# A two-layer hybrid encoder trunk: the order of the weight splits on GpSimd, of the gate products on TensorE, and the shift of the norm

### Which function is being tuned?

```python
for l in range(DEPTH):                                   # DEPTH = 2
    mod = (cond @ w_ada[l] + b_ada[l])[:, None, :]
    sh1, sc1, g1, sh2, sc2, g2 = jnp.split(mod, 6, axis=-1)
    h = rmsnorm(x, norm1_g[l]) * (1.0 + sc1) + sh1
    x = x + g1 * hybrid_mixer(h, ...)
    h = rmsnorm(x, norm2_g[l]) * (1.0 + sc2) + sh2
    x = x + g2 * peer_ffn(h, ...)

def hybrid_mixer(h, ...):
    (a_q, a_k, a_v, m_cq, m_ckv, m_kr, f_q, f_k, f_v, f_f, gate_cols) = jnp.split(h @ w_in, cuts, axis=-1)
    ...                        # o_a: sliding window, o_b: latent, o_c: forgetting attention
    gates = jax.nn.sigmoid(gate_cols + b_gate).reshape(bsz, seq, N_BRANCH, D_MODEL)
    y = gates[:, :, 0] * (branches[0] @ w_branch[0])
    for i in range(1, N_BRANCH):
        y = y + gates[:, :, i] * (branches[i] @ w_branch[i])
    return y @ w_out
```

### What does the change do?

- GpSimd splits the third gate tile (i = 2) of a step no longer at the end of the step before but at the start of its own step; in swa behind the query tile, and for the first step of mla in the stage mla.
- In the last step of mla, GpSimd splits tile i of the first fox step as gate i is done, instead of two tiles behind all gates and one in the stage fox.
- TensorE makes the first half of a slot's gate products behind the scores as before, the second half behind the transposes.
- The norms: ScalarE writes the rounded high part only; VectorE adds the shift within the subtraction that makes the low part.

```diff
--- before.py
+++ after.py
@@ -877,12 +877,16 @@
                     if u < len(units):
                         scores(u)
                     if stage in GATE_WORK:
-                        for i, k in gate_products(stage, u):
+                        ahead = gate_products(stage, u)
+                        for i, k in ahead[:len(ahead) // 2]:
                             gate_product(stage, layer, step, i, k, bool(beside))
                     if 2 <= u <= len(units) + 1:
                         turn(u - 2)
                         if stage == "swa":
                             release(stage, layer, step, u - 2)
+                    if stage in GATE_WORK:
+                        for i, k in ahead[len(ahead) // 2:]:
+                            gate_product(stage, layer, step, i, k, bool(beside))
                     if u >= 3:
                         output(u - 3)
                     for part in [p for after, p in beside if after == u]:
@@ -1162,9 +1166,8 @@
                 for k in range(KT):
                     act.wait_ge(stream_scaled.sem, stream_scaled.at(stage, layer, 0, k + 1))
                     shift = modT[:, b + k:b + k + 1]
-                    fn((hH if stage == "norm1" else h_parts[0])[:, k, :], hT[:, k, :], ACT.Identity, bias=shift)
-                    last = fn(hT[:, k, :], hT[:, k, :], ACT.Identity, bias=shift)
-                    last.then_inc(h_hi_done, 1)
+                    fn((hH if stage == "norm1" else h_parts[0])[:, k, :], hT[:, k, :], ACT.Identity, bias=shift
+                       ).then_inc(h_hi_done, 1)
                 leave(act)
 
             def square(stage, layer, step, n, parts, slot):
@@ -1501,8 +1504,10 @@
                             pool.sem_inc(held, 1)
                             nc.gpsimd.dma_start(z_dram[:, ds((step * STEP_GATES + (first + i)) * T, T)], mixT[:, i % 2, :]
                                                 ).then_inc(z_stored[i].sem, 16)
-                            if more:
+                            if more and i < 2:
                                 split_gate(where, step + 1, i)
+                            if where == "mla" and not more:
+                                split_tile("fox", 0, i)
 
                     if stage == "norm1":
                         for i in range(STEP_GATES):
@@ -1512,23 +1517,24 @@
                         for n in range(1, 7):
                             split_tile("shared", 0, n)
                     if stage == "swa":
-                        for i in range(STEP_GATES):
+                        for i in range(2):
                             split_gate("swa", 0, i)
                         with pool.Fori(0, PAIRS - 1) as step:
                             split_tile("swa", step, 0)
+                            split_gate("swa", step, 2)
                             pass_gates("swa", step, 0, True)
 
                         pool.sem_inc(tile_high.sem, 1)
                         pool.sem_inc(tile_split.sem, 1)
+                        split_gate("swa", PAIRS - 1, 2)
                         pass_gates("swa", PAIRS - 1, 0, True)
                     if stage == "mla":
                         with pool.Fori(0, PAIRS - 1) as step:
+                            split_gate("mla", step, 2)
                             pass_gates("mla", step, PAIRS * STEP_GATES, True)
+                        split_gate("mla", PAIRS - 1, 2)
                         pass_gates("mla", PAIRS - 1, PAIRS * STEP_GATES, False)
-                        for n in range(2):
-                            split_tile("fox", 0, n)
                     if stage == "fox":
-                        split_tile("fox", 0, 2)
                         with pool.Fori(1, PAIRS) as step:
                             for n in range(3):
                                 split_tile("fox", step, n)
@@ -1621,14 +1627,14 @@
                     for k in range(KT):
                         dve.wait_ge(h_hi_done, layer * (2 * KT) + (k + 1))
                         dve.sem_inc(held, 1)
-                        tt(hL[:, k, :], hT[:, k, :], hH[:, k, :].bitcast(F32), ALU.subtract)
+                        stt(hL[:, k, :], hT[:, k, :], modT[:, k:k + 1], hH[:, k, :].bitcast(F32), ALU.add, ALU.subtract)
                 else:
                     for k in range(KT):
 
                         dve.wait_ge(h_hi_done, layer * (2 * KT) + (KT + k + 1))
                         dve.sem_inc(held, 1)
-                        tt(h_parts[1][:, k, :], hT[:, k, :], h_parts[0][:, k, :].bitcast(F32), ALU.subtract
-                           ).then_inc(h_lo_done, 1)
+                        stt(h_parts[1][:, k, :], hT[:, k, :], modT[:, 3 * KT + k:3 * KT + k + 1], h_parts[0][:, k, :].bitcast(F32),
+                            ALU.add, ALU.subtract).then_inc(h_lo_done, 1)
                 leave(dve)
 
             def gain_and_rms(stage, layer, step, u):
```

### Where does the old version spend its time?

How to read it: one execution, slowest core, us unless ns; L and a number is a source line. 1 busy time by engine, 2 the same in 40 slices (tenths; PEclk the granted TensorE clock), 3 DMA queues, 4 the chain that set the end, 5 groups by cost and what they waited for, 6 DMA issues and landing times.

```text
span 4204.0 us, 61993 instructions
## 1 busy us (share of the span) xinstructions
PE 3787.5 (90%) x18366; PEld 3080.8 (73%) x18366; DVE 2675.1 (64%) x5116; ACT 1523.2 (36%) x2444; POOL 1555.2 (37%) x1068
## 2 busy tenths in 40 slices
PE   4777989989999999999957788898899999999998
PEld 3554665479999998888835446653899999988887
DVE  4453334156899868888744433331478998688886
ACT  3224433143444443333332243431334444433332
POOL 2331230045876662222123322300458766622221
PEclk8898989999999999999978989999999999999999
DMA  4341112234779899999633311122347799999995
GB/s 177 120 155 40 63 49 89 83 113 146 247 261 390 343 385 377 356 351 352 228 137 138 137 48 58 53 95 78 118 146 253 280 376 357 388 367 350 356 352 216
DMA packets 340966, 906.72 MB, mean 216 GB/s; under 512 B 28704, under 2 KB 160032, under 8 KB 337312
## 3 DMA queue, kind: packets, MB, share of 16 engines
q1 hardware_dynamic: 215824, 495.33, 33.5%
q0 software_dynamic: 84480, 306.22, 19.6%
q10 hardware_dynamic: 40464, 102.78, 6.3%
HBM read 788.87 MB, written 115.34 MB: 215 GB/s over the span
## 4 chain that ended last, share of the span: by engine, by line
PE 63%; DVE 16%; issue 10%; DMA 3%; POOL 3%; ACT 3%; POOLq 1%; DVEq 0%; ACTq 0%; SPq 0%; PEldq 0%
PE bank L712 16%; PE bank L714 15%; PE bank L713 15%; PE bank L723 8%; DVE arena L2045 3%; PE bank L872 2%; PE bank L843 2%; DVE gathered_rows L1954 2%; DVE arena L2051 2%; DVE arena L1994 1%; PE bank L786 1%; POOL u_lo L1541 1%; DMA W<-stream 1%; PE banks4and L858 1%; DVE arena L1991 1%
## 5 line engine op out<-in xcount | busy, mean ns | idle before, releaser
L1541 POOL TENSOR_TENSOR u_lo<-W,u_hi 128x1024 fp32r<-128x1024 f32 x272 | 689.6, 2537 | 831.9 <-ACT u_hi L1323 829.8
L712 PE MATMUL bank<-h_hi,u_hi 128*128 128x384 f32 (+1 forms) x2176 | 758.5, 349 | 48.9 <-POOL u_lo L1541 48.9
L713 PE MATMUL bank<-h_lo,u_hi 128*128 128x384 f32 (+1 forms) x2176 | 739.3, 340 | 0.0
L714 PE MATMUL bank<-h_hi,u_lo 128*128 128x384 f32 (+1 forms) x2176 | 738.9, 340 | 0.0
L712 PE MATMUL bank<-u_hi,a_hi 128*128 128x512 f32 x1536 | 598.4, 390 | 5.7 <-issue 5.7
L713 PE MATMUL bank<-u_lo,a_hi 128*128 128x512 f32 x1536 | 598.2, 389 | 0.0
L714 PE MATMUL bank<-u_hi,a_lo 128*128 128x512 f32 x1536 | 598.0, 389 | 0.0
L1406 ACT ACTIVATE u_hi<-W 128x1024 fp32r<-128x1024 f32 x256 | 271.7, 1061 | 650.4 <-PE bank L714 624.0
L712 PEld LDWEIGHTS bank<-h_hi,u_hi 128*128 128x128 f32 x2176 | 412.8, 190 | 60.1 <-issue 38.5
L2091 DVE TENSOR_TENSOR u_lo<-W,u_hi 128x1024 fp32r<-128x1024 f32 x256 | 313.5, 1224 | 164.0 <-ACT u_hi L1406 163.8
L713 PEld LDWEIGHTS bank<-h_lo,u_hi 128*128 128x128 f32 x2176 | 412.5, 190 | 5.5
(11 more groups left out here) (210 smaller groups left out, 6336.5 us busy)
## 6 DMA issues: line engine op xcount, KB each, us to landing
W<-tab_u SPq DMA_DIRECT2D x256, 512.0 KB, 4.3
W<-tab_v SPq DMA_DIRECT2D x256, 512.0 KB, 6.2
W<-stream SPq DMA_DIRECT2D x206, 512.0 KB, 4.6
act_scratch<-act_out ACTq DMA_DIRECT2D x256, 192.0 KB, 4.3
route_scratch<-arena ACTq DMA_DIRECT2D x24, 2048.0 KB, 11.5
act_in<-act_scratch SPq DMA_DIRECT2D x64, 768.0 KB, 6.7
g_cur<-route_scratch SPq DMA_DIRECT2D x64, 768.0 KB, 10.7
gate_raw<-gate_tiles POOLq DMA_DIRECT2D x48, 512.0 KB, 3.7
```

Of the source, the lines that this page charges most:

```text
L712: mm(out, w[0], a[0], start=first, stop=False)
L713: mm(out, w[0], a[1], start=False, stop=False)
L714: return mm(out, w[1], a[0], start=False, stop=last)
L1541: nc.gpsimd.tensor_tensor(u_parts[1][:, b, :], raw, u_parts[0][:, b, :].bitcast(F32), ALU.subtract).then_inc(col_lo.sem, 1)
```

### How fast was the old version?

| | us |
|---|---|
| median of 3 runs | 4214.59 |
| the profiled execution, its own time | 4205.63 |
| its span in the profile | 4204.0 |
| TensorE (PE) busy | 3787.5 (90%) |
| VectorE (DVE) busy | 2675.1 (64%) |
| GpSimd (POOL) busy | 1555.2 (37%) |
| ScalarE (ACT) busy | 1523.2 (36%) |

### What did the forecast say?

The prediction took TensorE to set the end in the token mixer, idle at borders while GpSimd splits weight tiles. About 64 us of gains and 5 us of new waits gave 4214.6 - 64 + 5 = 4156 us, between 4132 and 4184.

### Did it help?

Run time went down by 1.0%.

| | before | after |
|---|---|---|
| median | 4212.77 us (5 runs, 4202.56 to 4216.42) | 4165.66 us (5 runs, 4160.05 to 4175.71) |
| span in the profile | 4204.0 us | 4159.4 us |

The ratio is 0.9895, 95% interval [0.9873, 0.9917]: 47 us less by the medians, 44.6 us by the two spans. The forecast was 4156 us, between 4132 and 4184.

What follows compares the result with a forecast made beforehand.

Steps and rivals of the forecast that it cites:

- The query tile is ready 7.7 us earlier at four borders, 31 us: Window attention borders: query tile split done near 175.2, not 182.95, 7.7 us earlier, two times in each layer; 31 us.
- The third gate leaves the entry of the latent attention, 13 us: Entry of the latent attention: the third gate's load and split leave GpSimd's way, about 6.5 us each; 13 us.
- One tile split instead of two ahead of the forgetting attention, 7 us: Entry of the forgetting attention: one split of 3.5 us left behind the last gate instead of two; 7 us in all.
- Half-clock time given back, 12 us: TensorE after the gaps: shorter gaps give back most half-clock loss at four window borders, a little elsewhere; 12 us.
- The norms, 1 us: Norms: ScalarE loses eight activations, VectorE is then the chain with eight scalings and eight subtractions; perhaps 1 us gained.
- Spreading the gate products costs 5 us: Token mixer: spread gate products bring transposes nearer to the softmax scaling they wait for; 5 us of new waits.
- The rival: Transposes only just in time: each of 144 moved products becomes a wait, 101 us, kernel 4252 us; chance of slower 0.03.

### Why was the prediction right, and which of its terms were not?

The main cause of the gain is the place of the third gate's split in GpSimd's program. Before, the split of the next query tile stood behind the load and the split of the third gate tile, and TensorE stood still at two step borders of the window attention in each layer; a stage border waited in the same way. With this move alone the kernel took 4167.9 us against 4210.5, 42.6 of the about 47 us that the whole change gave. The forecast was 4156 us, the measurement 4165.7: the mechanism of the main terms was right, and three terms were sized too large, all to the same side. The forecast added up to 59 us of gain; the medians show 47 and the range took up the rest.

- *The query tile is ready 7.7 us earlier at four borders, 31 us.* Measured: the four waits fell from 34.0 to 7.7 us, 26.3 us. The step that missed is that the split would take its old 3.5 us in its new place. There VectorE is busy: the cast took 1.75 to 1.82 us at the four borders and not 1.04, at the first of them it began 0.3 us later behind the store than forecast, and 1.9 us of wait was left at each border. With these borders alone the kernel took 4180.5 us against 4207.4, 26.9 us.
- *The third gate leaves the entry of the latent attention, 13 us.* Measured: the waits fell from 10.4 and 10.3 to 6.2 us, 8.3 us. The step that missed is that the tile's load would leave the border with its split. Only the split left: the load is still issued there. Before, GpSimd waited 4.16 us for it to land; now its drain, the last instruction of a stage, stood right behind the issues of the load and the store and lasted 5.19 us. With these two issues moved behind the border TensorE waited 1.1 and 1.6 us, and the kernel took 4152.7 us against 4207.4.
- *One tile split instead of two ahead of the forgetting attention, 7 us.* Measured: 10.06 to 6.58 us in both layers, 7.0 us; with this part alone the kernel took 4203.0 us against 4210.5.
- *Half-clock time given back, 12 us.* This is the term that missed most. TensorE's busy time in the window attention of both layers fell from 321.7 to 316.1 us (granted clock 0.89 to 0.93 and 0.94), 5.5 us; but from the stage shared to the experts' first product, in both layers together, it fell only from 1335.7 to 1334.6 us, since the others took most of it back (the latent attention 3.0 us, the forgetting attention 1.9). Why they did is open. At one border a gap of 1.94 us was still followed by matmuls of 0.63 us, from 174.84 until 177.82.
- *The norms, 1 us.* ScalarE's chain halved, and VectorE's eight scalings and eight subtractions stayed, as forecast. TensorE's wait for the experts' first tile fell from 18.50 and 18.46 to 17.62 us, 1.7 us for the second norms; it was 18.46 to 18.50 us in every kernel with the old norms and 17.62 to 17.63 in every one with the new. The gap ahead of the stage shared, behind the first norms, was 28.6 and 28.7 us before and 28.1 and 27.4 after, but varied from 27.3 to 29.0 among kernels with the old norms, so nothing is shown for them.
- *Spreading the gate products costs 5 us.* The spread alone took 4213.7 us against 4210.5, ratio 1.001 [1.0001, 1.0019], a cost of 0.4 to 8 us. In layer one the transposes waited 11.9 us for the scaling instead of 7.7, and the gate products 2.8 us for their bank instead of 6.8. This second exchange was not in the forecast. The rival, in which each moved product turns into a wait and costs 101 us, is ruled out.

The terms as measured in the traces, 26.3 + 8.3 + 7.0 + 1.7 + 1.1, make 44.4 us, against 44.6 between the two spans. That this closes so well is partly luck: the waits that the spread moved about are not in it (transposes 9.2 us more in the whole trace, bank 6.5 us less), nor are smaller waits, and executions of one kernel differ by more than 10 us. Why the forgetting attention took 1.9 and 2.7 us longer in the changed kernel is not settled: it took between 155.3 and 159.3 us in kernels whose program for it is that of before.

### What carries over to other kernels?

Read the order of an engine that is off the critical path against what others wait for: GpSimd was busy 37% of the time, and the order of two of its splits was worth 27 us. Before counting a whole block of work as gone from a border, ask what stays behind it (here a drain behind issued transfers), and what the moved work will run beside. Spreading work to fill waits can just move them: here those for a bank shrank and those for the scaling grew. So time such a part alone.

### What did the runs show of the hardware?

- The drain of GpSimd at a stage border is not free when it has just issued transfers: with a load of 512 KB issued at 291.23 and a store of 256 KB at 291.84 it began at 291.81, took 5.19 us, and TensorE waited 6.2 us. With the issues moved behind the border it ended 1.9 us behind the subtraction that ran in it. At the entry of the forgetting attention, where a split of the tile stood between the last issue and the border, about 1.8 us of the drain were left behind the end of the split: it began at 506.94 and took 4.17 us, and the subtraction ended at 509.30. The store issued at 291.84 landed at 295.96, and the drain ended 1.03 us behind that; it was 1.03 us in layer two as well, and with the third gate's split moved alone, where the drain took 5.43 us. That speaks for a drain that waits until the transfers have landed, but no run moved the landing by itself, so it is not shown.
- VectorE and GpSimd hold each other up on tiles in SBUF. At the split of the query tile the changed kernel shows both directions: GpSimd's cast began at 170.12 while VectorE's product over 128x1024 ran until 170.99, and took 0.7 us longer; VectorE's scaling of 128x128 began 0.17 us behind GpSimd's subtraction and ended 0.08 us behind its end, 2.26 us for work of 0.29. The Trainium skill, page "SBUF — State Buffer", section "Who interferes with whom", states that the two share a pair of ports that an instruction holds for its whole length, and names tensor_scalar among those that can take it; the trace agrees. In all, VectorE's busy time rose from 2675.1 to 2702.4 us, and to 2696.8 with the third gate's split moved alone, where its instructions are those of before.
- TensorE's clock fell behind a short gap too: behind 1.94 us without a matmul the next ones started 0.43 us apart (1.2 GHz), and from 178.22 on 0.23 us apart (2.4 GHz). At the other three query-tile borders, with 1.90 to 1.92 us, the first matmul took 0.50 us and not the 0.79 seen at half clock, and the next 0.39 to 0.40. So gaps of nearly the same length ended either way.
